# First block kept along token rows, attention between projections, convolution taps as 64x64 quarter products

### What does this kernel compute?

```python
# first block
h = x + hybrid_mixer(rms_norm(x, norm_mix), ...)
h = h + peer_ffn(rms_norm(h, norm_ffn), ...)
x2 = rms_norm(h, final_norm)

def hybrid_mixer(u, ...):
    b_gate, c_gate, xc, q, k, v, g_conv, g_attn = split(u @ w_in)   # 3x1024, 3x1536, 2x1024 columns
    conv = sum(conv_w[i] * pad(c_gate * xc)[:, i:i + S] for i in range(3))
    y_conv = (b_gate * conv) @ w_conv_out
    q, k = partial_rotary(q), partial_rotary(k)
    # 8 heads x 3 groups (dilations 1, 4, 16), head width 64, masked; the groups are
    # weighted by the softmax of their log denominators, i.e. one softmax over all three
    y_attn = o @ w_attn_out                                          # o: 256 x 512
    merged = sigmoid(g_conv + gate_bias[0]) * y_conv + sigmoid(g_attn + gate_bias[1]) * y_attn
    return merged @ w_out

# second block, its first stage
def conformer_conv(x, ...):
    a, gate = split(x @ w_pw1 + b_pw1)
    h = a * sigmoid(gate)
    h = depthwise_conv(h, w_dw)          # 31 taps for each of 1024 channels, causal
    return silu(layer_norm(h + b_dw)) @ w_pw2 + b_pw2
```

### Which lines change?

The input comes in token rows, and both norms of the first block work there as the final norm did: sums of squares along a row, then products with a diagonal of the rows' scales that turn the rows to features. The w_out products leave token rows too, so h needs no transposition. The bias rows of the later attention are made by two products instead of sixteen. The attention's tiles are taken in pairs of heads, and their scores, transposes and value products are put between the 24 halves of gc, ga and conv_out; its result is written directly as high and low parts. The 31-tap convolution gives 16 taps to TensorE, each as two products of 64 rows by 64 columns (even taps on the diagonal quarters of the array, odd taps on the others, in a second bank whose halves ScalarE swaps back), from compact diagonals that GpSimd forms during the projection up. Table loads of ScalarE are called ahead of the norms, and the small lambda terms move into the first block. Cut to its core:

```diff
-PE_TAPS = 12
+PE_TAPS = 16
...
+BESIDE = ("gc", "ga", "conv_out")
+SCORES_AFTER = [0, 3, 6, 9, 12, 15, 17, 20]
+TURNED_AFTER = [2, 5, 8, 11, 14, 17, 19, 22]
+VALUES_AFTER = [3, 6, 9, 12, 15, 18, 20, 23]
...
+           ("before", P), ("ones", P), ("row", 1), ("base", 2 * NG), ("index", NG), ("half", HD)]
...
+    pack[:, K0["half"]:K0["half"] + HD] = np.tile(np.eye(HD), (2, 1))
...
+        def pair_banks(p, a):
+
+            return [bank[3 + 2 * a], bank[4 + 2 * a]] if p % 2 else [bank[2 + 5 * a]]
...
+        def mix_is_done(eng, tt, c):
+
+            if tt == 0:
+                eng.wait_ge(mixed, c + 1)
+            else:
+                eng.wait_ge(half_done, 2 * C0["w_out"] + 7 + c)
...
+            for tt in range(TT):
+                sp.dma_start(h_tok[:, tt, :], t_x[:, tt, :]).then_inc(x_loaded, 16)
+            sp.dma_start(const[:, :], t_const).then_inc(const_in, 16)
+            sp.dma_start(vec[:, :], t_vec).then_inc(const_in, 16)
...
+            pool.wait_ge(half_done, 2 * C0["up"] + 92)
+            for i in range(PE_TAPS):
+                nc.gpsimd.tensor_tensor(diag[:, i, :, :], C("half").unsqueeze(1).broadcast_to([P, DT, HD]),
+                                        vec[:, V0["w_dw"] + i * 8:V0["w_dw"] + i * 8 + 8].unsqueeze(2)
+                                        .broadcast_to([P, DT, HD]), ALU.mult).then_inc(diag_made, 1)
...
+            def token_products(name, x):
+
+                for tt in range(TT):
+                    pe.wait_ge(row_scaled, tile_norm(name, tt))
+                    for q in range(4):
+                        for k in (2 * q, 2 * q + 1):
+                            last = nc.tensor.matmul(token_out(name, k)[:, tt * P:(tt + 1) * P],
+                                                    x[:, tt, k * P:(k + 1) * P], token_scales[name][:, tt, :],
+                                                    start=True, stop=True)
+                        if tt == TT - 1:
+                            last.then_inc(final_t, 1)
...
+            pe.wait_ge(set_up, 1)
+            keep_busy(26)
+            pe.wait_ge(x_loaded, 2 * 16)
+            token_products("mix", h_tok)
+            pe.wait_ge(bias_loaded, 2 * 16)
+            for at, end in ((0, T), (T, RELS)):
+                last = nc.tensor.matmul(bank[3][0:HEADS, at:end], bias_in[:, RELS:RELS + HEADS],
+                                        bias_in[:, at:end], start=True, stop=True)
+            last.then_inc(rows_ready, 1)
...
+            def scores(p):
+
+                hp, qt = divmod(p, TT)
+                n = (qt + 1) * P
+                if p == 0:
+                    pe.wait_ge(rot_done, 12)
+                    for unit in range(U0["v"], U0["v"] + 6):
+                        evacuated(pe, unit)
+                if p >= 2:
+                    pe.wait_ge(o_low, 2 * (p - 1))
+                for g in range(GROUPS):
+                    for a in range(2):
+                        row = slice(a * HD, (a + 1) * HD)
+                        home = pair_banks(p, a)
+                        out = home[g // 2][:, g % 2 * T:g % 2 * T + n] if qt else home[0][:, g * P:(g + 1) * P]
+                        last = nc.tensor.matmul(out, qk[row, g * 4 + hp, qt * P:(qt + 1) * P],
+                                                qk[row, 12 + g * 4 + hp, 0:n], start=True, stop=True)
+                        if g == GROUPS - 1:
+                            last.then_inc(s_ready, 1)
+
+            def blocks(p):
+                return [(g, kt) for g in range(GROUPS) for kt in range(p % 2 + 1)]
+
+            def transposes(p):
+                for a in range(2):
+                    pe.wait_ge(p_ready, 2 * p + a + 1)
+                    for n, (g, kt) in enumerate(blocks(p)):
+                        last = nc.tensor.transpose(pair_banks(p, a)[n // 4][:, n % 4 * P:n % 4 * P + P],
+                                                   pr1[:, a, g, kt * P:(kt + 1) * P], ident)
+                    last.then_inc(t_ready, 1)
+
+            def values(p):
+                for a in range(2):
+                    pe.wait_ge(pt_ready, 2 * p + a + 1)
+                    bl = blocks(p)
+                    for n, (g, kt) in enumerate(bl):
+                        at = (g * HEADS + p // 2 * 2) * HD
+                        last = nc.tensor.matmul(pair_banks(p, a)[-1][:, 3 * P:4 * P], v1[:, kt, at:at + P],
+                                                pt1[:, a, n * P:(n + 1) * P],
+                                                start=(n == 0), stop=(n == len(bl) - 1))
+                    last.then_inc(pv_done, 1)
+
+            for n in range(24):
+                name, j = BESIDE[n // 8], n % 8 // 2
+                chunk, unit = C0[name] + j, U0[name] + j
+                if n % 2 == 0:
+                    evacuated(pe, unit - (3 if n < 4 else 2))
+                w = [v.rearrange("p (k n) -> p k n", k=DT) for v in arrived(2 * chunk + n % 2)]
+                for k in range(DT):
+                    if n == 16:
+                        split_in("conv", k, DT)
+                    last = three(beside_bank(unit)[:, n % 2 * T:(n % 2 + 1) * T], [v[:, k, :] for v in w],
+                                 [v[:, k, :] for v in (xh, xl)], k == 0, k == DT - 1)
+                last.then_inc(half_done, 1)
+                for p in pairs_after(VALUES_AFTER, n):
+                    values(p)
+                for p in pairs_after(TURNED_AFTER, n):
+                    transposes(p)
+                for p in pairs_after(SCORES_AFTER, n):
+                    scores(p)
...
+                w = [v.rearrange("p (k n) -> p k n", k=4) for v in arrived(2 * C0["attn_out"] + j)]
+                for ks in ((0, 1, 2), (3,)):
+                    if j == 0:
+                        pe.wait_ge(o_low, 16 if 3 in ks else 14)
+                    for n in range(2):
+                        for k in ks:
+                            last = three(ATTN_OUT[j][:, n * T:(n + 1) * T],
+                                         [v[:, k, n * P:(n + 1) * P] for v in w],
+                                         [v[:, k, :] for v in (o_h, o_l)], n + k == 0, k == 3,
+                                         skip_group_check=True)
+                last.then_inc(half_done, 1)
+            for j in (2, 3):
+                evacuated(pe, U0["conv_out"] + j)
+            for n in range(8):
+                kp, c = divmod(n, 2)
+                w = [v.rearrange("p (k n) -> p k n", k=2) for v in arrived(2 * C0["w_out"] + n)]
+                pe.wait_ge(x_ready, 4 * SPLITS["merged"] + kp + 1)
+                for tt in range(TT):
+                    for k in (2 * kp, 2 * kp + 1):
+                        last = three(W_OUT[tt][c][:, :], [v[:, k, tt * P:(tt + 1) * P] for v in (xh, xl)],
+                                     [v[:, k % 2, :] for v in w], k == 0, k == DT - 1, skip_group_check=True)
+                    if kp == 3 and tt == 0:
+                        last.then_inc(mixed, 1)
+                last.then_inc(half_done, 1)
+            keep_busy(14, 3)
+            token_products("ffn", h_tok)
...
-            def turn_h(i):
-
-                tt, half = divmod(i, 2)
-                if i >= 2:
-                    pe.wait_ge(h_copied, i - 1)
-                for k in range(4):
-                    last = nc.tensor.transpose(bank[6 + half][:, k * P:(k + 1) * P],
-                                               h[:, 4 * half + k, tt * P:(tt + 1) * P], ident)
-                last.then_inc(h_t, 1)
...
-                            pe.wait_ge(diag_made, n + 1)
-                            nc.tensor.matmul(bank[4 + pair_][:, k % 2 * T:k % 2 * T + T],
-                                             diag[:, n % DIAGS, :], glu[:, k, i:i + T],
-                                             start=(i == 0), stop=(i == PE_TAPS - 1))\
-                                .then_inc(diag_used, 1)
+                            pe.wait_ge(diag_made, i + 1)
+                            out = TAP_BANKS[pair_ % 2][i % 2]
+                            if i < 2 and k % 2 == 0 and pair_ >= 2:
+                                pe.wait_ge(pre_ready, 4 + pair_ - 1)
+                            for s in range(2):
+                                rows_ = slice(s * HD, (s + 1) * HD)
+                                home = slice((s ^ i % 2) * HD, ((s ^ i % 2) + 1) * HD)
+                                last = nc.tensor.matmul(out[home, k % 2 * T:k % 2 * T + T],
+                                                        diag[rows_, i, k, :], glu[rows_, k, i:i + T],
+                                                        start=(i < 2), stop=(i >= PE_TAPS - 2))
+                            last.then_inc(diag_used, 1)
...
+            def token_square(x, out, tt, c):
+
+                act_(out, x[:, tt, c * HALF:(c + 1) * HALF], ACT.Square,
+                     accum_out=token_power[:, 2 * tt + c:2 * tt + c + 1]).then_inc(squared, 1)
+
+            def token_sqrt(name, tt):
+
```

(205 more changed lines are left out.)

463 lines of the change are left out of this document (188 added, 275 removed).

### What does the profiler show before the change?

The page is one execution under the profiler, slowest core; times in us unless marked ns, Lnnn a source line. Parts: engine busy times, 40 slices in busy tenths (PEclk is TensorE's granted clock), DMA queues, the critical chain, the costliest instruction groups (busy, mean ns, idle before and its releaser), DMA issues. The chain is left out here.

```text
span 2178.0 us, 36687 instructions
## 1 busy us (share of the span) xinstructions
PE 2092.8 (96%) x12886; PEld 1861.6 (85%) x12886; DVE 1587.5 (73%) x2332; ACT 1295.0 (59%) x1976; POOL 30.2 (1%) x45
## 2 busy tenths in 40 slices
PE   7999998999999999999999999999999899999998
PEld 6999987899999999888888788788888797788886
DVE  4665466589987888655555579689999476799996
ACT  4334545454457777544444465578888464788884
POOL 1000000000000000000000000010000000100000
PEclk9999999999999999999999999999999999999999
DMA  5454522455554444555555522289999442499994
GB/s 196 165 165 166 173 78 98 154 185 183 183 176 144 137 139 142 184 193 193 193 193 193 193 86 78 78 305 367 367 373 361 159 137 93 154 369 372 374 366 179
DMA packets 119650, 437.91 MB, mean 201 GB/s; under 512 B 13482, under 2 KB 13525, under 8 KB 118896
## 3 DMA queue, kind: packets, MB, share of 16 engines
q1 hardware_dynamic: 117504, 426.82, 55.8%
q0 software_dynamic: 2032, 9.54, 1.3%
HBM read 432.63 MB, written 3.67 MB: 200 GB/s over the span
## 5 line engine op out<-in xcount | busy, mean ns | idle before, releaser
L545 ACT ACTIVATE wh<-ring 128x1024 fp32r<-128x1024 f32 x812 | 856.2, 1059 | 543.2 <-PE bank L818 519.2
L551 DVE TENSOR_TENSOR lows<-ring,wh 128x1024 fp32r<-128x1024 f32 x372 | 454.1, 1224 | 317.6 <-ACT wh L545 316.4
L816 PE MATMUL bank<-xh,wh 128*128 128x256 f32 x2080 | 602.5, 290 | 24.0 <-DVE xl L609 13.0
L817 PE MATMUL bank<-xl,wh 128*128 128x256 f32 x2080 | 591.7, 284 | 0.0
L551 DVE TENSOR_TENSOR wl<-ring,wh 128x1024 fp32r<-128x1024 f32 x440 | 529.5, 1223 | 81.0 <-ACT wh L545 64.9
L818 PE MATMUL bank<-xh,lows 128*128 128x256 f32 x1824 | 519.7, 285 | 0.0
L816 PEld LDWEIGHTS bank<-xh,wh 128*128 128x128 f32 x2080 | 402.3, 193 | 29.5 <-issue 23.2
L817 PEld LDWEIGHTS bank<-xl,wh 128*128 128x128 f32 x2080 | 402.6, 194 | 2.5 <-issue 2.4
L818 PEld LDWEIGHTS bank<-xh,lows 128*128 128x128 f32 x1824 | 353.6, 194 | 0.0
L816 PE MATMUL bank<-wh,xh 128*128 128x512 f32 (+1 forms) x704 | 258.4, 367 | 3.9 <-DVE xl L2360 1.2
L818 PE MATMUL bank<-wh,xl 128*128 128x512 f32 (+1 forms) x704 | 256.8, 365 | 0.0
(11 more groups left out here) (346 smaller groups left out, 2499.4 us busy)
## 6 DMA issues: line engine op xcount, KB each, us to landing
ring<-in_weights SPq DMA_DIRECT2D x812, 512.0 KB, 4.2
bias_rows<-big POOLq DMA_DIRECT2D x1, 1536.0 KB, 6.3
h<-in_x POOLq DMA_DIRECT2D x1, 1024.0 KB, 9.0
big<-in_keys POOLq DMA_DIRECT2D x1, 1024.0 KB, 5.0
kept_h<-big POOLq DMA_DIRECT2D x1, 1024.0 KB, 5.7
h<-kept_h POOLq DMA_DIRECT2D x1, 1024.0 KB, 5.0
pre_t<-in_last POOLq DMA_DIRECT2D x1, 1024.0 KB, 5.0
att_t<-bias_rows POOLq DMA_DIRECT2D x8, 128.0 KB, 2.5
```

Source lines behind the costliest of these rows:

```text
L545: nc.scalar.activation(hi, ring[:, x % RING, :], ACT.Copy).then_inc(hi_ready, 1)
L551: nc.vector.tensor_tensor(lo, ring[:, x % RING, :], hi.bitcast(F32), ALU.subtract)\
L816: nc.tensor.matmul(out, w[0], x[0], start=start, stop=False, **kw)
L817: nc.tensor.matmul(out, w[0], x[1], start=False, stop=False, **kw)
```

### How long did it take before?

| what | value |
|---|---|
| time, median of three runs | 2174.26 us (2171.8 to 2178.63) |
| profiled execution, its own time | 2179.98 us |
| its span | 2178.0 us |
| mean granted TensorE clock | 0.978 |
| TensorE (PE) busy | 2092.8 us, 96% |
| VectorE (DVE) busy | 1587.5 us, 73% |
| ScalarE (ACT) busy | 1295.0 us, 59% |
| GpSimd (POOL) busy | 30.2 us, 1% |
| TensorE idle before the first product of the first norm | 11.1 us |
| TensorE idle before L816, waiting for the low part of activations from L609 | 13.6 us over 8 times, longest 4.6 us |
| TensorE idle before L816, waiting for the 3-tap convolution (L2122) | 3.7 us over 2 times |
| VectorE idle before L2405, waiting for the DMA of slot numbers | 6.6 us |
| VectorE busy in the attention (289.0 to 349.5 us), its seven groups | 39.5 us |
| ScalarE busy there, its eight groups | 34.2 us |
| ScalarE rounding one weight half / VectorE forming its low part | 1.06 us / 1.22 us |

### What happened to the run time?

Faster: a run takes 2.5% less time than it did.

The changed kernel takes 2121.21 us (median of four runs) against 2173.03 us before: 51.8 us less. The ratio of the two is 0.9747, with a 95% interval of 0.9723 to 0.9772. One of the four runs took 6462 us; the ratio leaves it out, the median of the other three is 2120.58 us, and nothing here explains it.

A forecast was written before the change was run, and what follows sets the result against it. The prediction took TensorE to bound the kernel where the change acts. Savings of 11 + 3 + 20 + 8 + 6 + 5.3 + 1.5 + 8 = 63 us gave about 2112 us, range 2092 to 2140.

The forecast's parts named there:

- the attention, put between projections: First block's attention: its 60.5 us stretch would cost about 36 us of products plus 4 of stalls, saving 20 us.
- the bias rows, counted as a pure saving: Kernel start: without sixteen bias products and eight copies, and with row norm overlapping load, first projection starts 11 us earlier.
- The convolution: Convolution stage of 82 us, about 41 of it taps: moving 16 taps to TensorE's array quarters would save 8 us.
- VectorE as the end of the stage: Convolution: VectorE keeps 15 taps, some 48 us, beside 20 us of splits and two adds per pair, so it ends the stage.
- four quarters side by side: Convolution on TensorE: if the array's four quarters run side by side, 16 taps cost about 27 us.
- the risk named in the prediction: Convolution: 256 quarter products running one after another make 110 us of 41; with attention stalls, about 2188 us; slower 0.04.
- The 3-tap wait: TensorE wait in the stretch from projection c to the first rotation: claimed to give back 3 us.
- The final norm and the wait behind the lambda terms: Before the convolution: the 5.3 us wait behind the lambda terms goes and the final norm saves 1.5 us.
- The merge: Between attention and w_out: attn_out and the merge wait, 6.3 us with 2.5 busy, would give 8 us.
- The w_out products, second norm and transposes: After the merge: w_out in 512 columns, the second norm and the dropped transposes would give 6 us.

### Why was the prediction right, and where it missed?

The forecast was 2112 us, 62 us less than before, in a range of 2092 to 2140; the time is 2121.2 us, 51.8 us less. The direction, the range and the main terms held. The sum had one step missing and several terms too small, and the two partly cancelled. That the time came within 10 us of the forecast is in part luck.

**Main cause of the outcome: the attention, put between projections, stopped costing TensorE its waits and its slow pace.** Forecast: 60.5 us alone become 40 between the projections, 36 of products and 4 of stalls, a saving of 20 us. Measured: the stretch from gc to attn_out fell from 131.6 to 108.4 us, 23.2 us less, with 39.3 us for the attention, 3.2 us of them waits, as forecast. The granted clock of the stretch rose from 0.95 to 1.00. With the same pairs taken by themselves after the projections the stretch took 135.9 us and the kernel 2146.6 us, 25.4 us more; TensorE waited 16.8 us in that attention, and its products took 46.0 instead of 36.1 us, at a granted clock of 0.84. VectorE (70.3 us busy) and ScalarE (69.9 us) did fit beside the projections in 108.4 us, as was argued.

**The step that failed: the bias rows, counted as a pure saving.** The prediction said that without the sixteen bias products and eight copies the first projection starts 11 us earlier. It does, by 10.5 us. But it gave the store of these rows, the same 1536 KB, no term, although the diff lets it read eight partitions instead of 128, in another order. That store took 36.7 us instead of 6.3, the weights behind it landed in 11.1 us (median) instead of about 4, and TensorE waited 14.3 us in three waits, the longest 11.7 us. With a store of equal size from 128 partitions, partitions outermost, and other numbers in it, the waits were gone, the stretch from projection c to the first rotation took 80.8 instead of 98.2 us and the kernel 2096.9 us. With the sixteen products and eight copies put back, and the store as before, it took 2114.3 us, 6.9 us less than the change; the intervals overlap a little, but in the traces the same 6.9 us are gained by the first rotation and still there at the convolution. So this part of the change was a net loss, hidden in a large gain.

That the store caused the waits is shown. What made it slow is shown less sharply: both runs put back the 128 partitions and the order together. The trace has half of the DMA engines busy with it, at 46 GB/s, against all of them at 370 GB/s where it was put back; half the engines alone would make it some 8.5 us long (an estimate from the 370 GB/s), so most of the 36.7 us lies with the slow packets, 0.75 us each instead of 0.20.

On this the Trainium skill, in "SBUF — State Buffer", section "Door 1: The DMA port swizzle", says that a DMA's rate depends on how many of 16 ports its partitions reach, with about 27 GB/s for each; partitions 0 to 7 reach two. By that rule the store would take about 29 us (an estimate from the page: 1536 KB at 54 GB/s). The trace agrees in kind: 36.7 us, which is 43 GB/s, though no run here changes the partitions alone. The Trainium skill's "DMA: Bandwidth & Descriptors", section "Issuing engines are not separate DMA queues", says that transfers issued by different engines run on the same 16 DMA engines and interleave. The trace agrees: the store was GpSimd's and the weights came from another queue, yet they landed three times as late.

**The convolution.** Forecast: minus 8, with VectorE as the end of the stage, and four quarters side by side at 27 us for 16 taps. Measured: the four tap groups took 28.6 us, and the stretch fell from 70.1 to 57.9 us, with VectorE and TensorE both full; 3.3 us of the 12.2 were given back just behind it. There the products for the layer norm's mean and mean square waited 4.1 us for ScalarE's first squares, and in ScalarE's order these stood behind eight biased copies (3.3 us) and the swap of the odd taps' halves (1.2 us), which could start only after the last tap product. The prediction had no term for this swap. Net 8.9. With two quarters instead of four the stretch took 84.6 us and the kernel 2144.6 us, in one run; the risk named in the prediction, quarters one after another, lay on that side. (Its 2188 us leave out the 5 us of stalls that the sentence names: the terms give about 2193.) The Trainium skill, "TensorEngine Tiling (Array Packing)", section "Tiling Modes", lists 64x64 as four independent tiles; the rates of 0.11 us on four and 0.22 us on two agree.

**Mis-sized terms.** The 3-tap wait was put at 3 us. Beside it the slow clock after the start went too (0.85 granted from 28.1 to 43.0 us before), and without the store's waits c to the first rotation would have fallen by 7.6 us (88.4 to 80.8, as with the store from 128 partitions). The final norm and the wait behind the lambda terms were put at 6.8 us and gave 11.7 (5.1 and 6.6): the forecast took the 5.3 us of that wait and 1.5 for the norm and left out the clock. Before, 0.76 was granted between up and pw1 and 0.93 from there to the first tap, with waits of 4.7 and 5.3 us; after, 1.00 in both, with one wait of 0.6 us. The merge gave 6.8 for 8; the stretch that it was read from was only 6.3 us long. The w_out products, second norm and transposes gave 4.7 for 6: products of 512 columns saved little (the 192 parts of 256 columns started every 0.12 us, the 96 of 512 every 0.23), and two new waits of 1.1 us each for split weights stand in that stretch.

The sum as measured, up to pw2: start and first projections 10.5 + 7.6, attention 23.2, merge 6.8, w_out to the experts 4.7, final norm and lambda 11.7, convolution 8.9, less 17.4 for the store: 56 us. Against the 63 forecast, 10 us more were gained and 17 us lost.

### What carries over to other kernels?

When a diff makes data smaller at its source and the bytes moved stay the same, look at how many partitions a transfer now reads, at which dimension is now its outermost, and at what else is in flight: price it by what it delays, not by its own place off the path. A small-tile stage that alone leaves TensorE waiting on other engines is worth placing between large products whose other engines are half idle: check their busy time beside the length of the stretch. A step that is added behind the last product of a stage (here the swap) goes behind whatever the next stage needs from the same engine, where the data allow it; no run here tries this. In a stage where TensorE and VectorE are both nearly full, faster products should pay only together with work taken off VectorE; this is argued from the busy times, not tested.

### What did the runs show of the hardware that was not expected?

- A store of 1536 KB took 36.7 us from eight partitions with eight as its outermost dimension, 6.3 to 8.5 us from 128 with the partitions outermost (three kernels with the former: 35.7 to 36.7 us). Alone, the former kept half of the DMA engines busy at 46 GB/s, the latter all of them at 370 to 417 GB/s. While the slow one ran, halves of weights on another queue landed late: the median over the first 80 us was 11.1 us instead of 3.4 to 3.6.
- After a wait of 11.7 us TensorE's granted clock was 0.59 from 52 to 60 us, so part of that stretch ran at 1.2 GHz; in the kernel without the wait it was 1.00, 2.4 GHz. The waits cost 17.4 us for 14.3 us of idle time.
- Float32 products of 64x64 with 256 columns follow each other every 0.11 us when they take turns on all four quarters, 0.22 us on two; a full 128x128 one took 0.42 us before (24 in 10.2 us).
- GpSimd formed the compact diagonals in 27.8 us, 16 products of 128x512, while TensorE multiplied on in up without a wait; its group in the changed kernel's timeline:

```profile
1104.43 27.77 POOL L818 TENSOR_TENSOR att_t<-const,vec 128x512 f32<-128x512 f32 x16 [257.62 <-PE bank L864]
```
